# One step of latent projection tiles moved from the end of the delta rule to between levels of its inverse

## What was changed

One `("lat", 1)` goes from the line behind the delta rule's last turns to between levels 4 and 5, with a new `ahead("lat", 1)` in front of level 4. `ahead("gate_s", 6)` then stands behind it, and the last `gdn` turn comes one `lat` step sooner.

```diff
     yield from [("gdn", 1), ("gate_g", 1), ("gdn", 1), ("gate_g", 1), ("gate_s", 1), ("gdn", 1), ("gate_s", 1),
-                ("gdn", 1), ("gate_s", 1), ("ada0", 2), ("gdn", 4), ahead("gate_s", 6), ("ada0", 1), ("gdn", 4), ahead("gate_s", 7),
+                ("gdn", 1), ("gate_s", 1), ("ada0", 2), ahead("lat", 1), ("gdn", 4), ("ada0", 1), ("lat", 1), ahead("gate_s", 6), ("gdn", 4), ahead("gate_s", 7),
                 ("gdn", 4), ("ada0", 1)]
     yield from [("gate_s", 1), ("gdn", 1), ("xbc", 1)]
...
-    yield from [ahead("lat", 3), ("gdn", 1), ("xbc", 1), ("lat", 1), ("xbc", 1), ("lat", 1), ahead("lat", 5), ("gdn", None), ahead("lat", 7), ("ssd", 1)]
+    yield from [ahead("lat", 3), ("gdn", 1), ("xbc", 1), ("lat", 1), ("xbc", 1), ("gdn", None), ahead("lat", 5), ("ssd", 1)]
     for fill in ("lat", ("lat", "split wgo"), None, "wgo", "wgo", ("mla", "wgo"), None, "wgo"):
```

## The program it belongs to

```python
xn = rmsnorm(x, norm1_g)
proj = xn @ w_in                       # 1024 x 9744, split into all inputs
... = jnp.split(proj, split_at, axis=-1)   # z, xbc, dt, cq, ckv, kr, qkv, gz, gb, ga, gates
y_ssd = ssd_mixer(...)                 # state space
y_mla = mla_mixer(cq, ckv, kr, ...)    # attention from latents: the "lat" tiles
y_gdn = gdn_mixer(qkv, ...)            # delta rule, chunks of 64:
    sol = triangular_solve(a_mat + eye(64), rhs)   # for 8 heads and 4 chunks
```

## Baseline

| what | value |
|---|---|
| time, median of three | 2484.85 us |
| profiled execution, its own time / its span | 2484.22 / 2482.4 us |
| TensorE, VectorE, ScalarE, GpSimd busy | 96%, 57%, 50%, 12% |
| chain that ended last: PE, DVE, ACT, DMA | 82%, 9%, 4%, 2% |
| 160 to 168 us (level 4): PE / DVE busy, PE clock, DMA | 3.98 / 5.45 of 8.00 us, 0.79, 348 GB/s |
| 168 to 176 us: PE / DVE busy, PE clock, DMA | 6.43 / 5.42 of 8.00 us, 0.79, 57 GB/s |
| 176 to 184 us: PE / DVE busy, PE clock, DMA | 6.36 / 6.17 of 8.00 us, 1.00, 80 GB/s |
| 258 to 275 us (start of the state space part): PE / DVE busy | 16.07 / 15.09 of 17.00 us |

### Its profile

One profiled execution on the slowest core, in us unless ns is written; L12 is line 12 of the kernel. 1 busy time (PEld: TensorE's weight loads), 2 busy tenths in 40 slices (PEclk: granted clock), 3 DMA queues, 4 the chain that ended last, 5 costly groups with the idle time before them and its releaser, 6 DMA issues.

```text
span 2482.4 us, 48243 instructions
## 1 busy us (share of the span) xinstructions
PE 2391.7 (96%) x21350; PEld 2217.1 (89%) x21350; DVE 1424.7 (57%) x2157; ACT 1249.5 (50%) x1848; POOL 302.0 (12%) x171
## 2 busy tenths in 40 slices
PE   7989999999999899999999999999999999998999
PEld 6979998999999799899999886887789997788999
DVE  5773776665457467756655347643335554676554
ACT  5755655554466475456543367532223444354442
POOL 4214000000241220001000004200000001331000
PEclk9999999999999999999999999999999999999999
DMA  4344444555444443545553245333225532223554
GB/s 175 136 154 170 153 160 171 197 187 187 157 169 152 154 157 139 199 154 194 190 186 128 102 138 203 124 120 131 103 101 188 203 139 103 87 76 131 187 187 170
DMA packets 56064, 382.31 MB, mean 154 GB/s; under 512 B 6064, under 2 KB 9904, under 8 KB 10288
## 3 DMA queue, kind: packets, MB, share of 16 engines
q1 hardware_dynamic: 55104, 375.90, 42.2%
q10 hardware_dynamic: 752, 3.33, 0.4%
HBM read 377.11 MB, written 1.05 MB: 152 GB/s over the span
## 4 chain that ended last, share of the span: by engine, by line
PE 82%; DVE 9%; ACT 4%; DMA 2%; issue 2%; POOL 0%; DVEq 0%; ACTq 0%; POOLq 0%
PE ps L948 21%; PE ps L949 21%; PE ps L950 21%; DVE r L2226 3%; ACT r L1567 2%; PE ps L1029 1%; PE ps L1077 1%; PE ps L1031 1%; PE ps L1030 1%; DMA ring<-in_win 1%; PE ps L907 1%; PE ps L869 1%; PE ps L986 1%; PE ps L988 1%; PE ps L987 1%
## 5 line engine op out<-in xcount | busy, mean ns | idle before, releaser
L948 PE MATMUL ps<-r,r 128*128 128x256 f32 (+1 forms) x4464 | 1326.2, 297 | 5.3 <-DVE r L2283 1.9
L949 PE MATMUL ps<-r,r 128*128 128x256 f32 (+1 forms) x4464 | 1313.1, 294 | 0.0
L950 PE MATMUL ps<-r,r 128*128 128x256 f32 (+1 forms) x4464 | 1311.7, 294 | 1.0 <-issue 1.0
L2226 DVE TENSOR_TENSOR r<-ring,r 128x1024 fp32r<-128x1024 f32 (+2 forms) x558 | 677.6, 1248 | 519.6 <-ACT r L1567 519.4
L948 PEld LDWEIGHTS ps<-r,r 128*128 128x128 f32 x4464 | 842.4, 189 | 42.1 <-issue 9.5
L950 PEld LDWEIGHTS ps<-r,r 128*128 128x128 f32 x4464 | 842.0, 189 | 25.0
L949 PEld LDWEIGHTS ps<-r,r 128*128 128x128 f32 x4464 | 842.4, 189 | 24.2 <-issue 0.5
L1567 ACT ACTIVATE r<-ring 128x1024 fp32r<-128x1024 f32 (+1 forms) x614 | 613.2, 1039 | 294.5 <-DMA ring<-in_fo 69.3
L3164 POOL TENSOR_TENSOR slab<-slab 128x512 f32<-128x512 f32 (+1 forms) x20 | 28.6, 1432 | 1231.2 <-ACT slab L1683 1210.9
L3116 POOL TENSOR_TENSOR r<-ring,r 128x1024 fp32r<-128x1024 f32 x56 | 133.2, 2400 | 226.3 <-ACT r L1567 216.4
L2315 DVE SCALAR_TENSOR_TENSOR slab<-ps,v,slab 128x255 f32<-128x255 f32 (+1 forms) x168 | 68.0, 474 | 81.6 <-ACT slab L1635 81.6
(11 more groups left out here) (344 smaller groups left out, 2530.1 us busy)
## 6 DMA issues: line engine op xcount, KB each, us to landing
ring<-in_win SPq DMA_DIRECT2D x76, 1024.0 KB, 4.8
ring<-in_ada SPq DMA_DIRECT2D x48, 1024.0 KB, 4.8
ring<-in_fi SPq DMA_DIRECT2D x44, 1024.0 KB, 4.8
ring<-in_fo SPq DMA_DIRECT2D x36, 1024.0 KB, 4.8
ring<-in_wup SPq DMA_DIRECT2D x32, 1024.0 KB, 4.7
ring<-in_wdn SPq DMA_DIRECT2D x32, 1024.0 KB, 4.8
ring<-in_hin SPq DMA_DIRECT2D x20, 1024.0 KB, 4.8
ring<-in_nqkv SPq DMA_DIRECT2D x12, 1024.0 KB, 4.8
```

The costliest lines, as they stand in the source:

```text
L948: self.mm(o, hi[:, k - k0, cs], xh, k == 0, False)
L949: self.mm(o, hi[:, k - k0, cs], xl, False, False)
L950: i = self.mm(o, lo[:, k - k0, cs], xh, False, k == last)
L2226: self.tt(K.low(p), K.raw(p), K.high(p).bitcast(F32), ALU.subtract).then_inc(*self.up("w_lo_v", p))
```

## On the chip

Change in run time: +1.0%.

The changed kernel takes 2508.37 us (median of three, 2506.82 to 2514.55) against 2484.85 us: 23.5 us more, ratio 1.0104 with a 95% interval of 1.0085 to 1.0122. The profiled execution took 2506.82 us, its span is 2505.0 us, 22.6 us over the span before. No instruction of TensorE was added; its busy time rose by 5.7 us, so most of the difference is waiting.

A forecast was written before the change was run, and what follows sets the result against it. The prediction took TensorE to bound the kernel, waiting for VectorE inside the levels. Per layer +4.4 ahead of level 4, +5.2 between the levels and -4.5 at the end gave +5.1, for two layers +10: 2495 us, range 2483 to 2505.

The forecast's parts named there:

- the load lands near 164.2 and level 4 starts at 167.8: Ahead of level 4: VectorE starts 5.4 us later than 162.41, less 1 us from closing gaps, +4.4 us a layer.
- VectorE comes to level 5 some 8.3 us after the ada step between the levels: Between levels 4 and 5: step +5.8, later gate tiles' load and splits +6.6 in VectorE's arrival, gaps -1.4; sum +5.2 us.
- the 9.6 forecast: Levels, per layer: +4.4 us up to level 4's start and +5.2 us between the levels, taken together.
- the end gives back 4.5 of the step's 5.8 us: Delta rule's end: 5.8 us go, but VectorE is nearly full and the next latent split queues; estimated -4.5 us a layer.

The follow-up runs named there:

- the first filling: The changed kernel with 26 useless matmuls a layer in TensorE's order where the moved step had been: 2513.75 us, ratio 1.0126 to the kernel before.

## Afterwards

### Why the direction of the prediction was right and its size wrong

The forecast was 2495 us, 10 us more than before, with 2483 to 2505 as its range; 2508.4 us were measured, 23.5 us more.

**Main cause.** The step was taken from a place where it covered other engines' work, and its removal gave no time back. Between the delta rule's norm and the product with its output weights, ScalarE and VectorE work through logarithms, roots, a convolution, the last multiplications and the splits of the next latent tiles, each in its program order. Before, four steps of 5.8 us on TensorE ran over that without a wait for any of the splits, and the last step started 21.5 us behind the norm's first matmul. With three steps TensorE waits 1.53 and 2.82 us for splits, and the last step starts at 22.0 us: one step less, and not sooner. That step then takes 7.4 instead of 5.9 us at a lower granted clock. So the end lost 8.0 us in each layer, 16 in both: 5.84 that the removed step did not give back, 0.5 of later start, and about 1.6 from there to the product, nearly all of it slow matmuls. Two runs show it: with the end changed alone, the levels as before and the step moved to a fully busy place, the kernel took 2503.2 us, 19.2 over before; and with 5.8 us of useless matmuls a layer put back where the step had been, the last step again started at 22.0 us, the end took 55.3 us instead of the change's 56.8, and the kernel took 2506.3 us, no more than the 2508.4 without them.

**A part that was not separated.** With the step, the change dropped the early split of the last latent tiles, `ahead("lat", 7)`. Before, VectorE did that split directly behind the delta rule's last multiplications; in the change it stands behind the first operations of the state space part and starts at 270.44 us, where the multiplications ended at 267.65. That is 2.8 us, about the whole second wait. An estimate from these rows: with the split in its old place, that wait of 2.82 us and the 1.5 us of slow matmuls behind it, some 4 of the 8.0 us a layer, could have been saved. No run has three steps and the old place.

**The forecast that the load lands near 164.2 and level 4 starts at 167.8: right.** ScalarE's split began at 164.18 us and VectorE's first product of level 4 at 167.55, 5.1 us later than before. Up to the ada pair behind level 4 that cost 3.7 us in the first layer and 2.5 in the second, where 4.4 were forecast: a gap of 2.0 us inside level 4, in both layers before, was gone.

**The forecast that VectorE comes to level 5 some 8.3 us after the ada step between the levels, +5.2 us in all: right within 1 us.** The gate tiles' split waited for its load until 180.73 us and VectorE reached level 5 at 184.22, 8.6 us after the ada step's end at 175.6. The stretch grew by 4.4 us in the first layer and 6.0 in the second. The levels together grew by 8.1 and 8.5 us, against the 9.6 forecast. Of this 5.84 us are the step that came in, and 2.3 and 2.7 are lost beside it. Without the new split ahead of level 4 the levels took 2.5 and 0.8 us less than in the change, so this part is real but the smaller one (that kernel took 2501.2 us, 7.2 below the change, but of the 4.5 us between the two profiled executions 4.3 lie behind the second layer's end, where the program is the same).

**The forecast that the end gives back 4.5 of the step's 5.8 us: wrong, and this is the step that failed.** The end came out at +2.1 us a layer, 6.6 us off, 13 in both layers, as much as the whole miss of 13.4 (both layers' levels came 2.5 us below their forecast, and other places added 1.7). The prediction saw that VectorE was busy for 15.09 of the 17 us from 258 us on and that a split stood behind the delta rule's last operations, and allowed 1.3 us for it. It didn't lay out what each split waits for once a step is gone. The rows of before would have given most of it: ScalarE was busy almost without a break from 241.5 to 255.6 us, VectorE did the split for the third step from 254.66 to 257.02 us and TensorE began that step at 258.04, and VectorE began the delta rule's last multiplications only at 256.94. (A wait of 0.93 us ahead of the product is no sign of it: it is the same with four steps, with three and with the useless matmuls in place, since ScalarE splits the product's input behind the copy of TensorE's last step.) The forecast also gave nothing for the clock, about 1.5 us a layer.

**The clock.** Behind the wait of 1.53 us the granted clock was 0.57 from 262 to 266 us; filled with matmuls, it was 1.00. The Trainium skill, "TensorE: Matmul & The Clock Gate", Part 1, says that the gate goes by how busy TensorE has been recently. The trace agrees at this place: 1.00 without a gap and 0.57 behind one. But the length of the wait alone does not settle it. A wait of 2.1 us for VectorE in the state space part was followed by four matmuls (L1293) in 1.96 us in both layers before; in the second layer of the change the same four took 3.56 us behind 2.09 us, and with the end changed alone 3.63 us in both layers. And with the end changed alone, in the second layer, the step behind the wait of 1.52 us took 5.9 us; the next wait was then 4.32 instead of 2.81 us, so that the last step again started at 22.0 us, and that step took 8.4 us instead of 7.4. So a slow step in front of a wait costs nothing, and a slow last step costs its whole excess: that layer's end was 57.8 us, 1.0 more than the first's.

**What stays open.** With the splits at the end put ahead of the delta rule's last multiplications the kernel took 2501.7 us, 6.7 below the change, but the end itself gave only 1.3 and 1.6 us: the waits came back at the convolution (1.25 us) and at the split of the delta rule's output (3.78 us), and the step behind the latter took 8.3 us. The product itself started 3.6 us sooner than in the change, so the order has a share, and how much of the 8.0 us a layer is order and how much is one step too few was not separated. Why the clock falls behind one wait and not behind the same wait elsewhere is open too. An order that both fills the levels and leaves the end four steps was not tried.

### What to carry to other kernels

A step of dense work between two small stages is often there to cover a chain on other engines, even where TensorE shows no wait: before taking it away, lay out the chain from its start to the first instruction that needs it, with every operation that the other engines do in between, and count how many steps run over it. A place with hardly any idle time isn't a place with time to spare; it may be exactly full: here 5.8 us of useless matmuls in the gap cost nothing, and of the next 5.7 us, 5.0 showed in the stretch. A split that was placed early for the step that is moved has to be looked at again too. And where steps share a few load places, moving one also moves the loads behind it, so that a split put early in an engine's order can stand there until its load lands and hold up everything behind it.

### What was not expected of the hardware

- Behind a wait of 1.53 us the granted clock was 0.57 in the next 4 us, and a step of 48 matmuls went from 5.9 to 7.4 us, in both layers of the change; in other runs the same wait left the step at 5.9 us. A wait of 2.1 us was followed by full speed in two layers before and by half speed in the change's second. Behind 4.3 us of waiting a step took 8.4 us.
- A matmul of full f32 operands (128x128 by 128x256) appears as two records of 0.219 us, 0.438 us in all. Reading one record as one instruction made the first filling twice as large as meant.
- Inside level 4 there is a gap of 2.0 us that the profile puts down to no other engine, at the same instruction in both layers before; it was 2.3 to 3.1 us in two other runs, and gone where TensorE had waited 7.8 us just before. What it is was not tested.
